# Each 2 MB weight chunk as one transfer, packed as one 16 KB run per partition, with one landing semaphore per ring slot

**Profile.** The page is one execution under the profiler, slowest core; times in us unless marked ns, Lnnn a source line. Parts: engine busy times, 40 slices in busy tenths (PEclk is TensorE's granted clock), DMA queues, the critical chain, the costliest instruction groups (busy, mean ns, idle before and its releaser), DMA issues.

```text
span 1248.2 us, 20203 instructions
## 1 busy us (share of the span) xinstructions
PE 1081.3 (87%) x8230; PEld 706.2 (57%) x8230; DVE 344.7 (28%) x842; ACT 133.3 (11%) x280; POOL 72.9 (6%) x34
## 2 busy tenths in 40 slices
PE   4996798999999989998989798969998798889885
PEld 3865456666665646564656465645655465546552
DVE  6259677212121212121212021211211121202122
ACT  1102332000000000000000000000000100000002
POOL 0039350000000000000000000000000000000000
PEclk8897797999999989998999999999999999989998
DMA  9998357999999999999999999999999999999993
GB/s 353 364 378 331 133 185 251 370 387 387 386 387 387 386 386 387 387 386 387 384 387 386 382 383 386 386 384 382 387 387 382 386 387 384 382 386 387 380 387 121
DMA packets 228383, 450.44 MB, mean 361 GB/s; under 512 B 8534, under 2 KB 11912, under 8 KB 228264
## 3 DMA queue, kind: packets, MB, share of 16 engines
q1 hardware_dynamic: 227792, 447.57, 97.9%
q10 hardware_dynamic: 360, 1.00, 0.2%
q0 software_dynamic: 144, 0.52, 0.1%
HBM read 447.99 MB, written 1.07 MB: 360 GB/s over the span
## 4 chain that ended last, share of the span: by engine, by line
PE 47%; SPq 33%; DMA 7%; DVE 6%; issue 5%; ACT 1%; POOLq 0%; POOL 0%; DVEq 0%; ACTq 0%
SPq L338 32%; PE bank L1102 19%; PE bank L1168 9%; DMA ring<-w_down 6%; PE bank L864 4%; PE bank L1069 3%; PE bank L1099 2%; PE bank L1077 2%; DVE prob L648 2%; DMA ring<-w_ada 1%; PE bank L984 1%; PE bank L915 1%; PE bank L1156 1%; ACT late L527 1%; DVE prob L568 1%
## 5 line engine op out<-in xcount | busy, mean ns | idle before, releaser
L1102 PE MATMUL bank<-ring,late 128*64 128x256 f32 x4096 | 487.9, 387 | 36.7 <-issue 27.9
L1102 PEld LDWEIGHTS bank<-ring,late 128*64 128x64 f32 x4096 | 295.7, 139 | 195.6 <-issue 50.5
L1168 PE MATMUL bank<-ring,late 128*64 128x256 f32 x2048 | 230.1, 381 | 26.6 <-ACT late L527 22.0
L1168 PEld LDWEIGHTS bank<-ring,late 128*64 128x64 f32 x2048 | 143.2, 137 | 106.5 <-ACT late L527 29.6
L771 DVE TENSOR_SCALAR late<-bank 128x512 f32<-128x512 f32 x32 | 22.1, 692 | 276.4 <-PE bank L1102 276.4
L1099 PE MATMUL bank<-hT,late 128*64 128x256 f32 x512 | 80.0, 391 | 15.2 <-DMA ring<-w_gate_up 15.1
L778 DVE TENSOR_SCALAR late<-bank 128x256 f32<-128x256 f32 x64 | 27.1, 424 | 236.3 <-PE bank L1102 236.3
L791 DVE COPY late<-bank 64x512 f32<-64x512 f32 x32 | 21.8, 683 | 249.1 <-PE bank L1168 249.1
L1069 PEld LDWEIGHTS bank<-late,xn_rows 128*128 128x128 f32 x544 | 64.7, 199 | 6.5 <-issue 6.2
L1069 PE MATMUL bank<-late,xn_rows 128*128 128x128 f32 x544 | 68.0, 285 | 0.2 <-DVE late L735 0.2
L1077 PE MATMUL bank<-late 128*128 128x512 f32 x128 | 62.9, 637 | 4.9 <-issue 4.9
(11 more groups left out here) (152 smaller groups left out, 632.1 us busy)
## 6 DMA issues: line engine op xcount, KB each, us to landing
ring<-w_gate_up SPq DMA_DIRECT2D x256, 1024.0 KB, 14.2
ring<-w_down SPq DMA_DIRECT2D x128, 1024.0 KB, 14.2
ring<-w_ada SPq DMA_DIRECT2D x24, 1024.0 KB, 14.4
ring<-w_in SPq DMA_DIRECT2D x8, 1024.0 KB, 15.0
ring<-w_out SPq DMA_DIRECT2D x4, 1024.0 KB, 14.1
late<-bias_lines SPq DMA_DIRECT2D x1, 2048.0 KB, 17.5
x_rows<-x SPq DMA_DIRECT2D x2, 512.0 KB, 3.9
gates<-b_ada_row SPq DMA_DIRECT2D x2, 512.0 KB, 10.4
```

The source lines that it names most:

```text
L1102: last = pe.matmul(to[half * SLOTS:(half + 1) * SLOTS, c * QW:(c + 1) * QW], xT_e[:, e // 2 % 2, k, odd * SLOTS:(odd + 1) * SLOTS], ring[: ...
L1168: last = pe.matmul(Y[rows * SLOTS:(rows + 1) * SLOTS, c * QW:(c + 1) * QW], actT[:, blk * P + part * SLOTS:blk * P + (part + 1) * SLOTS], ...
```

**Starting point.**

| | us |
|---|---|
| median of 3 runs (lowest, highest) | 1248.06 (1247.72, 1251.1) |
| the profiled execution, span from first to last instruction | 1248.2 |
| PE busy (of the span) | 1081.3 (87%) |
| DVE busy | 344.7 (28%) |
| ACT busy | 133.3 (11%) |
| POOL busy | 72.9 (6%) |
| 450.44 MB moved, mean over the span | 361 GB/s |

**Computes.**

```python
mod = silu(c) @ w_ada + b_ada                  # 1024 x 6144: shift, scale, gate for two sub-layers
h = rmsnorm(x, g_attn) * (1 + scale_a) + shift_a
proj = h @ w_in + b_in                         # 1024 x 2304: q, k, v of two groups of heads
o = concat(moba_attention(...), swa_attention(...))
x = x + gate_a * (o @ w_out + b_out)           # 1024 x 1024
h = rmsnorm(x, g_ffn) * (1 + scale_f) + shift_f
top_val, top_idx = top_k(h @ w_router + b_router, 4)      # 4 of 32 experts for each token
for e in range(32):
    gu = h @ w_gate_up[e] + b_gate_up[e]       # 1024 x 2048
    g, u = min(gu[:, :1024], 7), clip(gu[:, 1024:], -7, 7)
    y = ((u + 1) * g * sigmoid(1.702 * g)) @ w_down[e] + b_down[e]    # 1024 x 1024
    out = out + combine[:, e:e+1] * y
return rmsnorm(x + gate_f * out, g_final)
```

**Modification.** The host lays every chunk out in HBM as it will lie in the slot: 128 partitions of 16 KB each, contiguous (`blocks`), the head's chunks in the order of use in `w_head`, KV_S apart as 128 x 8 KB in `w_kv`, the experts' in `w_experts`. SP loads a chunk with one transfer of 2 MB, after a single wait for both halves of the old chunk to be used. A slot has one landing semaphore, `chunk_in[slot]`, and everyone waits for the whole chunk. The places where a consumer waited for the second half in mid-chunk are gone. `half_used` still counts in halves. The bytes moved, the order of the chunks and the computation are the same.

```diff
-        half_in = [[sem(f"half_in{i}_{hf}") for hf in range(2)] for i in range(RING)]
+        chunk_in = [sem(f"chunk_in{i}") for i in range(RING)]
@@ def wait_chunk
+            eng.wait_ge(chunk_in[n % RING], landed if it is None else it * (16 * EPB * CPE // RING) + landed)
@@ sync, the head
-                for hf in range(2):
-                    if n >= RING:
-                        sp.wait_ge(half_used, 2 * (n - RING) + hf + 1)
-                    sp.dma_start(ring[:, n % RING, hf * HT:(hf + 1) * HT, 0:w],
-                                 source[kind][hf * HT * P:(hf + 1) * HT * P, first:first + w].rearrange(
-                                     "(k p) n -> p k n", p=P)).then_inc(half_in[n % RING][hf], 16)
+                if n >= RING:
+                    sp.wait_ge(half_used, 2 * (n - RING) + 2)
+                dst = ring[:, n % RING].rearrange("p k n -> p (k n)")
+                if (kind, first) == KV_S:
+                    sp.dma_start(dst[:, 0:KT * 256], w_kv).then_inc(chunk_in[n % RING], 16)
+                else:
+                    sp.dma_start(dst, w_head[HEAD_CHUNKS.index((kind, first))]).then_inc(chunk_in[n % RING], 16)
@@ sync, load_experts
-                        for hf in range(2):
-
-                            sp.wait_ge(half_used, it * (2 * EPB * CPE) + (2 * (n - RING) + hf + 1))
...
+                        sp.wait_ge(half_used, it * (2 * EPB * CPE) + (2 * (n - RING) + 2))
+                        sp.dma_start(ring[:, n % RING].rearrange("p k n -> p (k n)"),
+                                     w_experts[bass.ds((p * EPB + e) * CPE + j, 1)].rearrange("a p n -> p (a n)")
+                                     ).then_inc(chunk_in[n % RING], 16)
@@ vector, ada_chunk
-                wait_half(v, n, 0)
+                wait_chunk(v, n)
...
-                    if k == HT:
-                        wait_half(v, n, 1)
@@ tensor, products and the second product
-                        if k % HT == 0:
-                            wait_half(pe, n, k // HT, it)
+                        if k == 0:
+                            wait_chunk(pe, n, it)
@@ kernel (host)
+    def blocks(w):
+
+        lead, (rows, cols) = w.shape[:-2], w.shape[-2:]
+        w = w.reshape(*lead, KT, P, cols // CW, CW)
+        m = len(lead)
+        return w.transpose(*range(m), m + 2, m + 1, m, m + 3).reshape(*lead, cols // CW, P, KT * CW)
```

More of the change, by code:

```diff
@@ L102, in mask_rows, with build @@
     return rows
-def build(nc, x, vectors, w_ada, b_ada_row, w_in, b_in_row, w_out, b_out, rel_table,
-          sinks, w_router, b_router, w_gate_up, b_gate_up, w_down, b_down, g_final, bucket_hot, masks,
+def build(nc, x, vectors, w_head, w_kv, b_ada_row, b_in_row, b_out, rel_table,
+          sinks, w_router, b_router, w_experts, b_gate_up, b_down, g_final, bucket_hot, masks,
           toeplitz, out):
@@ L223, in build, with wait_chunk @@
         G, U, T, Y = bank[4], bank[5], bank[6], bank[7]
-        def wait_half(eng, n, hf, it=None):
+        def wait_chunk(eng, n, it=None):
             landed = 16 * (n // RING + 1)
-            eng.wait_ge(half_in[n % RING][hf], landed if it is None else it * (16 * EPB * CPE // RING) + landed)
-        def wait_chunk(eng, n):
-            for hf in range(2):
-                wait_half(eng, n, hf)
+            eng.wait_ge(chunk_in[n % RING], landed if it is None else it * (16 * EPB * CPE // RING) + landed)
         def chunk_no(kind):
@@ L292, in _ @@
             sp.dma_start(col[:, 0:VECS], vectors).then_inc(vec_in, 16)
-            source = {"ada": w_ada, "in": w_in, "out": w_out}
             for n, (kind, first) in enumerate(HEAD_CHUNKS):
@@ L302, in _ @@
                                  ).then_inc(bias_in, 16)
-                w = min(CW, source[kind].shape[1] - first)
-                for hf in range(2):
-                    if n >= RING:
-                        sp.wait_ge(half_used, 2 * (n - RING) + hf + 1)
-                    sp.dma_start(ring[:, n % RING, hf * HT:(hf + 1) * HT, 0:w],
-                                 source[kind][hf * HT * P:(hf + 1) * HT * P, first:first + w].rearrange(
-                                     "(k p) n -> p k n", p=P)).then_inc(half_in[n % RING][hf], 16)
+                if n >= RING:
[5 more added lines that the diff above has]
+                    sp.dma_start(dst, w_head[HEAD_CHUNKS.index((kind, first))]).then_inc(chunk_in[n % RING], 16)
                 if n == RING - 1:
@@ L878, in ada_total @@
                     n = chunk_no(ADA[i])
-                    wait_half(pe, n, 1)
+                    wait_chunk(pe, n)
                     pe.wait_ge(sc_ready, 1)
@@ L960, in kv_piece @@
                 n = chunk_no(KV_S)
-                w = ring[:, n % RING]
+                w = ring[:, n % RING].rearrange("p k n -> p (k n)")[:, 0:KT * 256].rearrange("p (k n) -> p k n", k=KT)
                 if i == 0:
@@ L1208 @@
     w_o = np.concatenate([w_o[:512], w_o[512:].reshape(2, 4, DH, D).transpose(1, 0, 2, 3).reshape(512, D)])
+    def blocks(w):
[3 more added lines that the diff above has]
+        return w.transpose(*range(m), m + 2, m + 1, m, m + 3).reshape(*lead, cols // CW, P, KT * CW)
+    head = {"ada": blocks(np.asarray(w_ada)[0]), "in": blocks(w_q[:, :4 * CW]), "out": blocks(w_o)}
+    w_head = np.stack([head[kind][first // CW] if (kind, first) != KV_S else np.zeros((P, KT * CW), np.float32)
+                       for kind, first in HEAD_CHUNKS])
+    w_kv = w_q[:, 4 * CW:].reshape(KT, P, 256).transpose(1, 0, 2).reshape(P, KT * 256)
+    w_experts = np.empty((NE, CPE, P, KT * CW), np.float32)
+    w_experts[:, 0:4] = blocks(np.asarray(w_gate_up)[0])
+    w_experts[:, 4:CPE] = blocks(np.asarray(w_down)[0])
     arrays = {
@@ L1213 @@
                                    columns(b_in_blocks, D_IN // P)], axis=1),
-        "w_ada": np.asarray(w_ada)[0], "b_ada_row": np.asarray(b_ada)[0],
-        "w_in": w_q, "b_in_row": b_in_0,
-        "w_out": w_o, "b_out": np.asarray(b_out)[0], "rel_table": np.asarray(rel_table), "sinks": np.asarray(sinks)[0],
+        "w_head": w_head, "w_kv": w_kv, "b_ada_row": np.asarray(b_ada)[0], "b_in_row": b_in_0,
+        "b_out": np.asarray(b_out)[0], "rel_table": np.asarray(rel_table), "sinks": np.asarray(sinks)[0],
         "w_router": np.asarray(w_router)[0], "b_router": np.asarray(b_router)[0],
-        "w_gate_up": np.asarray(w_gate_up)[0],
-        "b_gate_up": np.asarray(b_gate_up)[0],
-        "w_down": np.asarray(w_down)[0], "b_down": np.asarray(b_down)[0], "g_final": np.asarray(g_final),
+        "w_experts": w_experts.reshape(NE * CPE, P, KT * CW), "b_gate_up": np.asarray(b_gate_up)[0],
+        "b_down": np.asarray(b_down)[0], "g_final": np.asarray(g_final),
         "bucket_hot": bucket_table(), "masks": mask_rows(),
```

**After the run.** The edit saved 3.1% of the run time.

| | before | changed |
|---|---|---|
| median, us (lowest to highest, 4 runs each) | 1249.58 (1247.72 to 1254.19) | 1211.47 (1210.86 to 1212.02) |
| profiled execution, its own time | not given | 1211.37 |
| its span, us | 1248.2 | 1209.6 |

The ratio is 0.9691, with an interval of [0.9666, 0.9716]: 3.1% faster. The forecast was 1211 us for the median; its sum was made against the span of 1248.2 and gave 1210.5, where the span is now 1209.6. Set against each other like this, 1211 and 1211.47 look closer than they are: the time of an execution is 1.7 to 1.9 us more than its span in all four runs of the changed kernel.

What follows compares the result with a forecast made beforehand. It took the loop to start bound by PE, then by the transfers, with PE binding all eight bodies after the change. Last matmul 1190.4 + 18.6 behind it + 1.5 for the head = 1210.5, forecast 1211 us; range 1203 to 1238 (0.85).

Steps and rivals of the forecast that it cites:

- What bounds the kernel: Loop: starts bound by PE, then by transfers (130.7 us a body); after the change PE binds all bodies at 123.2 us.
- The rate: Ring loads: 9.5 ns a run plus 37.6 ns a kilobyte, so 429 GB/s with 16 KB runs instead of 387.
- The formula for a loop bound by the transfers: Whole kernel if transfers stay the bound at R GB/s: time is 245.6 + 387000 / R us.
- The packets: Ring's queue: 227,792 packets fall to about 38,700, or some 120,000 if runs are cut to 4 KB.
- That the rate does not rise: First rival, ring loads: HBM or SBUF limits, or runs are cut up; R = 384 gives 1253 us; chance 0.07.
- That it rises too little: Second rival, ring loads: 390 to 399 GB/s give 1238 to 1216 us; chance 0.08.
- Late instructions: Third rival: 77 instruction packets each wait behind a 16 KB run and PE stands, 41 us, 1252 us; chance 0.05.
- The head: Before the first expert: waiting for whole chunks starts DVE's w_ada near 12.2 us and costs 1.5 us, range -6 to +8.
- an operation of DVE behind one more of POOL's: Fourth rival, head: slips by a POOL operation, 7 us; 1203 to 1219 us, in rare cases beyond; slipping further 0.03.
- The end: After the loop's last matmul: scatter, normalisation and store stay at 18.6 us, untouched by the change.
- The coarse waits in the loop: Loop: whole-chunk waits and later refills cost nothing when PE binds; were transfers the bound, 1.6 us plus 1.9 us.
- The two rules: Trainium skill against the forecast: HBM side binds at about 358 GB/s; three cycles a packet give 403 GB/s.

Runs made afterwards that it cites:

- two light kernels: Bias product and two of eight row tiles per w_gate_up chunk left out, in the changed kernel (1151.96 us) and the kernel before (1240.81 us).
- light_after: Changed kernel with the bias product and two of eight row tiles of every w_gate_up chunk left out on PE: 1151.96 us, ratio 0.9215.
- the two kernels with 2 KB runs: Changed kernel with 2 KB runs: chunks packed contiguously, 1259.42 us; or weights in the old HBM layout, one transfer per chunk, 1256.64 us.
- the six kernels in the table of runs: Packed 1, 2, 4 KB runs: 1363.79, 1259.42, 1213.29 us; old layout, one transfer: 1256.64; packed 8 KB halves: 1206.66; the change, 16 KB: 1211.47.
- the two best kernels: Changed kernel unedited, 1211.04 us, and the kernel before with weights packed as 8 KB halves, old waits kept, 1210.04 us; five runs each.

**Why the prediction was right or wrong.**

**What bounds the kernel: right.** Reading the chain in time, with PE's pace taken from bodies in which nothing waited for data, gave 123.2 us a body; 122.8 were measured. Over the five bodies measured this is 2.0 us, the largest part of the 2.9 us that the loop came out shorter by. The two light kernels show the exchange of bounds directly: the same edit gave 60 us against 11, and 8 of the 11 came with the stream's rate.

**The rate: right.** A line through 1 KB and 2 KB runs, with the store of 4 KB rows as a test, gave 429 GB/s for 16 KB; 428 to 430 were measured, and 410 and 423 for 4 and 8 KB. The formula for a loop bound by the transfers, 245.6 + 387000 / R, gave 1364 and 1152 us for runs of 1 KB and for light_after, with R put at 346 and 427, 2 GB/s below the line for the instruction packets; 1363.8 and 1152.0 were measured. What it says of the last landing held, 1341.9 and 1129.7 against 1342.2 and 1129.9; the last digits of the times are luck, since the end behind it was 2.2 us shorter than in the formula and the times are some 1.8 us above the spans (1362.3 and 1150.1). For the two kernels with 2 KB runs the formula was 4 and 6 us short. The slower had the late clock in the head: its gather started at 217.51, 8.7 us later than before, where the formula has 1.5. The other's profiled execution had the early clock and took 1252.5, against 1253.

**The packets: off by a tenth, for a reason that can be read.** Forecast were about 38,700 in the ring's queue, 35,360 came. The 3,376 between 38,736 and that are 16 for each of the 211 transfers that are gone, and the packets under 512 B fell by just as many, from 8,534 to 5,158. Each transfer brings 16 small packets beside its runs; the forecast counted the runs alone. The time does not hang on it.

**The rivals.** That the rate does not rise fell by the packets' length and the rate. That it rises too little fell too. Late instructions: the stand at the loop's jumps is 3.3 to 4.0 us, as before (3.56), with 16 KB runs beside it; behind the loop it was 2.15 us instead of 4.11. If each jump brings instructions in anew, as the light kernels suggest, the ring's long runs made that no dearer. The price that I put on a rate that stays, 1253 us, was nearly that of the single transfer alone, 1256.6: the change's one-transfer half is a small loss by itself.

**The head: a term mis-sized.** DVE starts at 12.02, forecast 12.2, and POOL at 90.75, with the delay there down to 0.6 us, forecast 1.2. But "I take 1.5 us" for the whole head measured 5.8 us (the gather at 214.57 instead of 208.81). It is inside the -6 to +8 that I gave, for another reason: not an operation of DVE behind one more of POOL's, but 5 us of TensorE's clock at its low level, which I had not considered. The steps of DVE and POOL fell as before.

**The end: also mis-sized, the other way.** The 18.6 us behind the last matmul were taken over unchanged; it was 1209.6 - 1193.25 = 16.3 us, mostly because PE stood 2.15 us for its next instruction in place of 4.11. So the sum of 1210.5 against a span of 1209.6 owes part of its closeness to errors that cancel: head +4.3, loop -2.9 (978.7 us from the gather to the last matmul against 1190.4 - 208.8 = 981.6), end -2.3.

**The coarse waits in the loop: right.** They cost nothing, PE waits for no chunk. Where the transfers bind they cost what was worked out at the end, 3.70 us of matmuls behind the last landing (forecast 3.57).

**The two rules.** With one core running, 430 GB/s were measured. The Trainium skill says in "DMA: Bandwidth & Descriptors" (Bandwidth, Where 436 GB/s comes from) that the HBM side binds at about 358, a figure that it gets by dividing a stack's bandwidth by two cores; it did not bind here. The three cycles for each packet of the same page of the Trainium skill (Why small descriptors are slow) would, as an estimate, give 403 GB/s for 16 KB from the 387 for 2 KB; the six kernels in the table of runs bear out some 9.5 ns for each run instead, and 428. As an estimate by those three cycles of 67, a run of 2 KB would have 3.8 ns of its 84.7 as its own price, so the rows show two and a half times that, not three as I wrote.

**What to carry to other kernels.**

Before you make transfers faster, find the pace of the engine behind them, in a stretch in which it waits for nothing: here it capped a stream that could go 10% faster at a 3% shorter kernel, and 4 KB runs would have been enough. In this kernel the rate of the loads was set by the length of their contiguous runs; two lengths of run in one trace gave the line on which three longer ones, up to 16 KB, were then found. One large transfer with one semaphore is no gain in itself: it makes the first consumer and the last wait for more.

**What the runs showed of the hardware.**

- Rates of loads from HBM to SBUF with a full queue, one core running: 348 GB/s with runs of 1 KB, 387 to 389 with 2 KB, 410 with 4 KB, 423 with 8 KB, 428 to 430 with 16 KB; at 2 KB, where it was tried, neither the size of the transfer (1 or 2 MB) nor where the runs lie in HBM changed the rate (389 GB/s from 15 to 40 us in all three kernels).
- Issuing a transfer of 128 x 16 KB takes SP 0.33 us (median of 192 in the loop of the changed kernel), one of 512 x 2 KB while the queue was full 2.38 us (median in the kernel before). The shortest of these 384 took 0.37 us, so SP was held back by the full queue and not by its own work; read as the price of an issue, 2.38 us would mislead.
- Each transfer of the ring brings 16 packets under 512 B beside its runs: 211 transfers fewer were 3,376 such packets fewer.
- The granted clock of TensorE can stay at 1.2 GHz for 12 us in which PE is busy without a gap, where nearly the same instructions had 2.4 GHz in another kernel. It moves the gather of the first expert by 5 us, more than the difference between the two best kernels (1.0 us between their medians on one chip).
